# Six weight tiles of the input projection stand behind other modulation tiles

## The diff under test

The table `IN1_TILE` is read by TensorE alone. Weight tiles 0 to 5 stand behind modulation tiles 20, 25, 37, 41, 52 and 63, in place of 23, 31, 39, 47, 55 and 63. Loads, splits, rounds and column matmuls keep their places.

```diff
-        IN1_TILE = {16 * (k // 2) + (23, 31)[k % 2]: k for k in range(6)}
+        IN1_TILE = {20: 0, 25: 1, 37: 2, 41: 3, 52: 4, 63: 5}
```

## What the kernel has to compute

```python
sh_x, sc_x, gt_x = jnp.split((jax.nn.silu(c) @ w_ada[l] + b_ada[l])[:, None, :], 3, axis=-1)
sh_c, sc_c, gt_c = jnp.split(jax.nn.silu(c_ctx) @ w_ada[l] + b_ada[l], 3, axis=-1)
h_x = rms_norm(x, norm_g[l]) * (1 + sc_x) + sh_x
h_c = rms_norm(hc, norm_g[l]) * (1 + sc_c) + sh_c
px = split_cols(h_x @ w_in[l])
pc = split_cols(h_c @ w_in[l])
```

## Where the time went without the edit

| | kernel before |
|---|---|
| median of three runs | 2225.31 us |
| the profiled execution | 2223.98 us |
| its span, first to last instruction | 2222.2 us |
| TensorE busy | 2184.2 us, 98% of the span |
| mean granted clock of TensorE | 0.994 |
| the modulation stage, first tile to the last | 9.6 to 113.3 us |

### Profiler output for the unedited kernel

The page is one execution under the profiler, slowest core; times in us unless marked ns, Lnnn a source line. Parts: engine busy times, 40 slices in busy tenths (PEclk is TensorE's granted clock), DMA queues, the critical chain, the costliest instruction groups (busy, mean ns, idle before and its releaser), DMA issues.

```text
span 2222.2 us, 30014 instructions
## 1 busy us (share of the span) xinstructions
PE 2184.2 (98%) x11306; PEld 1805.1 (81%) x11306; DVE 1418.3 (64%) x2122; ACT 997.7 (45%) x1482; POOL 97.5 (4%) x114
## 2 busy tenths in 40 slices
PE   5999999999999999999999999999999999999999
PEld 1588888997778888888778888888888888888887
DVE  2267665646745676787787545687878787644455
ACT  3243242334544444555465434544444444444443
POOL 1010100102010120000000000000000000000000
PEclk8999999999999999999999999999999999999999
DMA  9976565543045666565412565666666666665575
GB/s 372 383 227 216 199 206 180 163 124 94 10 132 189 200 203 199 172 188 172 150 39 85 179 192 181 212 191 182 189 188 189 189 182 195 198 190 190 190 239 168
DMA packets 209660, 408.17 MB, mean 184 GB/s; under 512 B 15369, under 2 KB 23953, under 8 KB 208144
## 3 DMA queue, kind: packets, MB, share of 16 engines
q1 hardware_dynamic: 205536, 386.71, 55.3%
q0 software_dynamic: 3120, 15.71, 2.4%
q10 hardware_dynamic: 896, 4.28, 0.5%
HBM read 399.44 MB, written 7.21 MB: 183 GB/s over the span
## 4 chain that ended last, share of the span: by engine, by line
PE 93%; DVE 2%; DMA 2%; ACT 1%; issue 1%; POOL 0%; SPq 0%; DVEq 0%; ACTq 0%
PE bank L2071 54%; PE bank L2081 19%; PE bank L2085 10%; DMA ada_ring<-in_w_ada 2%; PE bank L2205 1%; PE bank L2315 1%; PE bank L2302 1%; PE bank L2263 1%; PE bank L2493 1%; PE bank L2229 1%; PE bank L2214 1%; DVE wlo L1267 1%; PE bank L2402 0%; PE bank L2385 0%; PE bank L2305 0%
## 5 line engine op out<-in xcount | busy, mean ns | idle before, releaser
L2071 PE MATMUL bank<-whi,xhl 128*128 128x512 f32 (+2 forms) x3776 | 1137.6, 383 | 2.0 <-DVE wlo L1267 1.9
L1267 DVE TENSOR_TENSOR wlo<-raw,whi 128x1024 fp32r<-128x1024 f32 (+2 forms) x649 | 773.0, 1204 | 469.8 <-ACT whi L763 448.8
L763 ACT ACTIVATE whi<-raw 128x1024 fp32r<-128x1024 f32 (+2 forms) x649 | 664.2, 1046 | 670.5 <-PE bank L2071 356.5
L2071 PEld LDWEIGHTS bank<-whi,xhl 128*128 128x128 f32 x3776 | 696.4, 188 | 137.4 <-DVE wlo L1267 3.7
L2071 PE MATMUL bank<-wlo,xhl 128*128 128x512 f32 (+2 forms) x1888 | 720.5, 382 | 0.0
L2081 PE MATMUL bank<-xhl,whi 128*128 128x512 f32 x1792 | 489.4, 394 | 0.0
L2071 PEld LDWEIGHTS bank<-wlo,xhl 128*128 128x128 f32 x1888 | 354.7, 188 | 67.5
L2081 PEld LDWEIGHTS bank<-xhl,whi 128*128 128x128 f32 x1792 | 306.3, 189 | 41.5 <-issue 0.3
L2085 PEld LDWEIGHTS bank<-xhl,wlo 128*128 128x128 f32 x1792 | 275.0, 189 | 38.2
L2085 PE MATMUL bank<-xhl,wlo 128*128 128x256 f32 x1792 | 285.0, 281 | 0.0
L1932 DVE TENSOR_TENSOR up_x<-bank,up_x 128x256 f32<-128x256 f32 x88 | 31.1, 416 | 70.8 <-ACT up_x L770 70.8
(11 more groups left out here) (358 smaller groups left out, 1392.2 us busy)
## 6 DMA issues: line engine op xcount, KB each, us to landing
raw<-in_w_in SPq DMA_DIRECT2D x216, 512.0 KB, 4.1
raw<-in_w_up SPq DMA_DIRECT2D x176, 512.0 KB, 3.7
raw<-in_w_out SPq DMA_DIRECT2D x96, 512.0 KB, 4.6
raw<-in_w_down SPq DMA_DIRECT2D x88, 512.0 KB, 4.7
ada_ring<-in_w_ada SPq DMA_DIRECT2D x64, 512.0 KB, 11.5
gate_w<-in_w_ada SPq DMA_DIRECT2D x32, 512.0 KB, 3.9
raw<-in_w_ple_gate SPq DMA_DIRECT2D x32, 512.0 KB, 4.8
raw<-in_w_in SPq DMA_DIRECT2D x16, 384.0 KB, 3.4
```

The costliest lines, as they stand in the source:

```text
L763: nc.scalar.activation(whi[:, slot, 0:size], raw[:, slot, 0:size], ACT.Copy).then_inc(hi_ready, 1)
L1267: tt_(wlo[:, slot, 0:size], raw[:, slot, 0:size], whi[:, slot, 0:size].bitcast(F32), ALU.subtract).then_inc(lo_ready, 1)
L2071: ins = mm(b4[tt][:, 0:width], x[:, o:o + P], w, start=k == 0 and i == 0, stop=k == last and i == 2)
```

## Timing with the edit

Run time stayed within half a per cent, up by 0.28%.

The changed kernel takes 2229.91 us (median of 10 runs, 2228.08 to 2234.23) against 2225.07 us for the kernel before (10 runs, 2223.49 to 2226.24): a ratio of 1.0028 with an interval of 1.0020 to 1.0037, 4.8 us slower. The prediction was 2231.7 us, 2227.9 to 2234.9. The profiled execution takes 2228.49 us with a span of 2226.7 us, 4.5 us over the span of before. Single executions of either kernel lie several us apart, and that matters for what follows: the stage itself lost twice as much as the medians tell.

What follows compares the result with a forecast made beforehand. Bound: TensorE, busy 2184.2 of 2222.2 us, with load waits in the stage. Terms -5.14 + 0.6 (more batches) + 2.3 + 5.0 + 3.6 = +6.4 us gave 2231.7 us (+0.29%), range 2227.9 to 2234.9 us.

Steps and rivals of the forecast that it cites:

- Load waits, -5.14 us: TensorE's waits for the loads of tiles 28 to 31 and 46, 47 go away: -5.14 us.
- that bound: Rival: tile 63's load sets the stage end, at most about 1.2 us sooner, 2224.1 us; chance 0.05.
- Copies, 3 x 0.77 us: Ahead of tiles 24, 40 and 56, TensorE waits for ScalarE's copy of bank 4: 0.77 us each, +2.3 us.
- Column chain, 2 x 2.5 us: Ahead of rounds 6 and 10, TensorE waits on scale and shift through VectorE and ScalarE: 2.5 us twice, +5.0 us.
- The clock, +3.6 us: Granted clock falls to 0.50 near tile 33 and near tile 49, 1.78 us each: +3.6 us.
- The sum: Whole kernel: -5.14 + 0.6 + 2.3 + 5.0 + 3.6 = +6.4 us, profiled execution 2230.4 us, median 2231.7 us.
- 2.8 without the clock: Stage loss from all terms except a fall of the granted clock: +2.8 us, 2228.1 us.
- Carried behind 121 us: TensorE is busy without a gap from 121 to 155 us, so what the stage loses before is carried on.
- The rival of a clock that stays high: Granted clock stays high behind the new waits, all else holds: +2.8 us, 2228.1 us; chance 0.18.
- the rule of the Trainium skill: Clock falls come from long idle gaps; the gap ahead of rounds 6 and 10 is shorter, so clock cost is nothing.

Runs made afterwards that it cites:

- The version with the covers kept: Kernel before with weight tiles 1, 3 behind tiles 25, 41, rounds 6, 7 behind 37 and 10, 11 behind 53: 0.9997 of the kernel before, 2220.76 us.
- tiles 0, 2 and 4 alone: Kernel before with only weight tiles 0, 2 and 4 moved, to behind modulation tiles 20, 37 and 52: 1.0001 of the kernel before.
- The edit that keeps the clock up: Changed kernel with ten added matmuls, result unused, behind the column matmuls of tiles 31 and 47: 1.0019 of the kernel before.
- the second profile: Both kernels run and profiled once more, nothing edited: changed kernel 2230.94 us against 2221.99 us for the kernel before, ratio 1.0040.
- The pure delay: Kernel before with 80 added matmuls, result unused, behind tile 63: 1.0039 of the kernel before, 8.7 us slower.

## Afterwards

### Why the prediction was right, and where its numbers were off

The direction and the range held, and each wait stood where it was put. Some sizes were off, and the time came out near the forecast partly by luck.

- **Load waits, -5.14 us.** Gone, as worked out. The version with the covers kept shows what they were worth at most: 1.9 us, since the last load then sets the end. I had put that bound at 1.2; with the ring freed sooner, the load of tile 63 was issued at 98.8 us in place of 103.0 and landed sooner too.
- **Copies, 3 x 0.77 us.** Three waits of 0.70 to 0.74 us. Right. That they count only because no load wait follows is what tiles 0, 2 and 4 alone showed.
- **Column chain, 2 x 2.5 us.** 2 x 2.42 us. Right.
- **The clock, +3.6 us.** Two falls, at 76.4 and 103.7 us, near the places named. Two rounds, tiles 33 to 37 and weight tile 2 should take 1.02 + 2.70 + 5.66 us; in the timeline above they took 1.90 (76.45 to 78.35) and 9.08 (78.35 to 87.43), 1.6 us more. Rounds 10 and 11, tiles 49 to 52 and weight tile 4 should take 1.02 + 1.84 + 5.66 and took 1.90 and 9.36 (106.69 to 116.05), 2.7 us more. Together 4.3 us: mis-sized by 0.7, since the second low stretch is 6.7 us long and slowed all of tiles 49 to 52 (3.57 us, 106.69 to 110.26, in place of 1.84); weight tile 4 lost only 0.1. The edit that keeps the clock up gave back 3.9 to 4.2.
- **A term that I left out, 0.8 to 1.7 us.** Tile 21 started at 58.29 us, in the second profile at 57.40; 49.99 + 0.98 + 5.66 would be 56.6. Tile 19 was later in this execution (50.83), and the low stretch behind the first column matmuls reached tiles 19 and 20 (granted clock 0.50 from 46.9 to 52.3 us). In the three other kernels with weight tile 0 in this place, tile 21 started at 56.85 to 57.51 us. In the kernel before such lateness is taken out of the waits for tiles 28 to 31: in its second profile tile 24 starts 1.0 us later than in the first (59.39 and 58.37), and the stage still ends at 112.99 us, no later. Without load waits it is carried. I worked on the times of one execution as if they were the kernel's.
- **The sum.** 2.8 without the clock, 4.3 and 1.7 make 8.8 of the 8.98 us that the stage lost; predicted were 6.4. The median of the first comparison (4.8 us) lies under that and the second (8.9 us) near it. So 2231.7 us came nearer to 2229.91 than the steps deserve: the stage cost 2 us more than I worked out, and the comparison told less. Tile 33 (78.35 us) and the end of the last tile (122.2 us) also came later than the forecast had them (75.9 to 77.9, and 119).
- **Carried behind 121 us.** The profiles seemed to say that half was given back. The pure delay (8.7 us, 5.8 to 11.6, for 9.7 added) and the second profiles (8.6 us at the end of the stage, 9.0 at the end of the program) say no: falls of the clock near 384 and 1190 us come and go.

**The rival of a clock that stays high** fell, and with it the rule of the Trainium skill ("TensorE: Matmul & The Clock Gate", section "Why this matters for your kernels") as I applied it. The gap alone (2.42 us) is shorter than it warns of, and the clock fell four times in two profiles. Ahead of each fall TensorE did the same: column matmuls of two columns, one tile and the wait. With the wait filled, or with five or six tiles in its place, the clock stayed at 1.00, so the wait is a needed part. Whether it would bring the clock down without the column matmuls ahead of it, no run here separates.

### What to carry to other kernels

A piece of work that can stand anywhere in an engine's queue is best seen as cover: before it is moved into one wait, list the waits that it hides where it stands. Cover is worth something only while the engine is the late one; a bare copy costs nothing ahead of a wait for loads and its full length once those are gone. And when single executions differ by more than the effect, compare the end of the changed stage in two profiles of each kernel rather than the spans.

### What was not expected of the hardware

The later falls of the granted clock belong to an execution, not to the kernel: of the kernel before, one profile has low stretches at 384 us (3.3 us) and 1190 us (6.6 us), another only the first; of the changed kernel, one has none of them and the other one at 392 us. Of all ten profiles of this document, eight have a fall between 380 and 400 us and two have one near 1190. The pair at 384 and 1190 us was worth the 4.3 us between the shifts of 8.97 and 4.71 us above, as much as the whole difference of the first comparison.
